# A recurrent layer's tables and sums laid out anew on one core: stacked power tables, folded coefficients, sums in PSUM

### What is the reference?

```python
h = rmsnorm(x, g0)
dt = exp(log_dt)[:, None]; zr, zi = lr * dt, li * dt
a_r, a_i = exp(zr) * cos(zi), exp(zr) * sin(zi)
coef_r = ((a_r - 1) * lr + a_i * li) / (lr*lr + li*li)
coef_i = (a_i * lr - (a_r - 1) * li) / (lr*lr + li*li)
bb_r, bb_i = coef_r * br - coef_i * bi, coef_r * bi + coef_i * br
# for every token: state = a * state + bb . u          (complex, per group)
# y = c_r . state_r - c_i . state_i + d_skip * h
g = gelu(y)
z = g @ w_glu                                          # (256,1024) @ (1024,2048)
mix = z[:, :1024] * sigmoid(z[:, 1024:])
```

### What was edited?

The 64 groups are reordered on the host, which also tiles the parameters, so that each is one DMA. A half of the partitions holds the real part and the other the imaginary part of a stacked table, whose phase is shifted by a per-partition constant ahead of one sine; negative powers are no longer made. The coefficients (`coef`) are multiplied into power tables of 8 x 64 (`wx`, `wy`) instead of into B. GpSimd makes no products. For `ca`, VectorE makes both products and the sum; for the input side it makes the two products, TensorE turns each, and the chunk sums add them in PSUM. The taps are made for all four row groups of TensorE, for each group two matmuls (rows as they are, and shifted by 16 columns) plus one against the identity that adds the skip term, and the shifting DMAs move 32 rows each. The output side now comes ahead of the input side. Turning by the phase and the scan go by quarters, the swapped copy of the sums comes from a second transpose, and the outputs of a step and from the state add up in PSUM. ScalarE copies them, TensorE turns them, and GELU is applied to the turned values; the DMA back to token rows is gone. The GLU weights' loads wait for other stages, and their rows are taken interleaved.

```diff
             sp.wait_ge(sem("toep_zero"), 1)
             for half in range(2):
-                sp.wait_ge(sem("taps_ready"), NB // 2 * (half + 1))
-                gs = slice(half * (G // 2), (half + 1) * (G // 2))
-                for m in range(STEP):
-                    sp.dma_start(toep[CH * m:CH * (m + 1), gs, CH * m:P],
-                                 taps[half][0:CH, :, 0:P - CH * m]).then_inc(sem("toep_in"), 16)
+                sp.wait_ge(sem("taps_copied"), 2 * (half + 1))
+                for q in range(4):
+                    for pair in range(4):
+                        rows = slice(2 * CH * pair, 2 * CH * (pair + 1))
+                        width_of = P - 2 * CH * pair
+                        dst = toep[rows].rearrange("p (k q) n -> p q k n", q=4)[:, q]
+                        sp.dma_start(dst[:, half * NK // 2:(half + 1) * NK // 2, P - width_of:P],
+                                     taps[2 * CH * q:2 * CH * (q + 1), half * NK // 2:(half + 1) * NK // 2, 0:width_of])\
+                            .then_inc(sem("toep_in"), 16)
...
-            sp.wait_ge(sem("toep_in"), 16 * 2 * STEP)
-            for n in (2, 3):
-                glu(n)
-            sp.wait_ge(sem("states_ready"), 1)
-            for n in (0, 1):
-                glu(n)
-
...
-            for n in range(4, len(GLU_ORDER)):
...
+            sp.wait_ge(sem("taps_made"), 4)
+            glu(0)
+            sp.wait_ge(sem("sums_T"), 4)
+            glu(1)
+            sp.wait_ge(sem("y_made"), 4)
+            for n in range(2, len(GLU_ORDER)):
                 glu(n)
...
-            pool.wait_ge(sem("iotas"), 3 + HALF)
-            pool.wait_ge(sem("r8_ready"), 1)
-            chain(nc.gpsimd.tensor_tensor(sin_c, bcast_last(small[:, 6, :], NC), bcast_mid(iota_c[:, 0:NC], G),
-                                          ALU.mult))
...
-            pool.wait_ge(sem("tables_ready"), 1)
-            for b in range(2 * NB):
-                g = slice((b % NB) * GB, (b % NB + 1) * GB)
...
-                left, right, n = (bbi, yy2, STEP) if b < NB else (ci, yy, STEP + 1)
...
-                nc.gpsimd.tensor_tensor(
-                    dst, left[:, g, :].rearrange("p g (o i) -> p g o i", o=1).broadcast_to([P, GB, n, CH]),
-                    right[:, :, g].rearrange("p n (g o) -> p g n o", o=1).broadcast_to([P, GB, n, CH]),
-                    ALU.mult).then_inc(sem("product"), 1)
...
+            pool.wait_ge(sem("skip_in"), 16)
+            rows = dI[0:2 * CH]
+            nc.gpsimd.affine_select(out=rows, in_=rows, compare_op=ALU.is_equal, fill=0.0, base=0,
+                                    pattern=[[0, G], [-1, 2 * CH]], channel_multiplier=1).then_inc(sem("dI_ready"), 1)
...
+            for b in range(4):
+                if b == 1:
+                    trig(sin_c, sin_c, cos_c, cos_c, CYCLE, "phi_ready", "turn_ready", halves[:, 3:4])
+                act.wait_ge(sem("taps_made"), b + 1)
+                nc.scalar.activation(taps[:, 4 * b:4 * b + 4, :], ps[:, b, :].rearrange("p (k n) -> p k n", n=P),
+                                     ACT.Copy).then_inc(sem("taps_copied"), 1)
...
+                for part in range(2):
+                    act.wait_ge(sem("ba_transposed"), 2 * b + part + 1)
+                    if b >= 2 and part == 0:
+                        act.wait_ge(sem("chunk_sums"), b - 1)
+                    nc.scalar.activation(wint[b % 2][part], ps[:, 2 * part:2 * part + 2, :]
+                                         .rearrange("p b (g m) -> p (b g) m", m=P), ACT.Copy)\
+                        .then_inc(sem("wint_ready"), 1)
+                if b >= 3 and b % 2:
+                    sums_of((b - 3) // 2)
+            sums_of(3)
...
+            for j in range(4):
+                act.wait_ge(sem("y_made"), j + 1)
+                nc.scalar.activation(ytok[:, :, 64 * j:64 * j + 64].rearrange("p l (k i) -> p l k i", i=CH),
+                                     ps[:, 4 + j, :].rearrange("p (k l i) -> p l k i", l=STEP, i=CH), ACT.Copy)\
+                    .then_inc(sem("y_copied"), 1)
...
+                for pair in range(2):
+                    nc.scalar.activation(g_half[h][:, 2 * pair:2 * pair + 2, :]
+                                         .rearrange("p q (c l) -> p q c l", l=STEP),
+                                         ps[:, 2 * h:2 * h + 2, :].rearrange("p b (l q c) -> p (b l) q c", q=4, c=NC)
+                                         .rearrange("p l q c -> p q c l")[:, 2 * pair:2 * pair + 2],
+                                         ACT.Gelu_apprx_tanh).then_inc(sem("g_ready"), 1)
...
-            dve.wait_ge(sem("mag_ready"), 2)
-            dve.wait_ge(sem("trig_ready"), 2)
-            chain(TT(cosn, cosn, mag, ALU.mult))
-            chain(TT(sinn, sinn, mag, ALU.mult))
-            re, im = slice(0, 64), slice(64, P)
-            up, down = slice(0, STEP + 1), slice(STEP + 1, NPOW)
-            chain(nc.vector.tensor_copy(xx[re], cosn[re, up, :]))
...
-            chain(nc.vector.tensor_copy(yy2[im], cosn[im, down, :]))
...
-            TT(cross, br, fi, ALU.mult).then_inc(sem("cross_ready"), 1)
-            chain(TT(bbr, br, fr, ALU.mult))
-            chain(TT(tmpb, bi, fi, ALU.mult))
-            chain(TT(bbr, bbr, tmpb, ALU.subtract))
...
+            chain(TT(cfi, t1, den, ALU.mult))
+            dve.wait_ge(sem("trig_ready"), 2)
+            chain(TT(xx, xx, mag, ALU.mult))
+            chain(TT(yy, yy, mag, ALU.mult))
+
+            fr, fi = bcast_mid(cfr, STEP), bcast_mid(cfi, STEP)
+            for dst, first, second, op in ((wx, xx, yy, ALU.add), (wy, yy, xx, ALU.subtract)):
+                own, other = angx[:, 0:STEP, :], wtmp
+                chain(TT(own, first[:, 0:STEP, :], fr, ALU.mult))
+                chain(TT(other, second[:, 0:STEP, :], fi, ALU.mult))
+                for n in range(STEP):
+                    last = TT(dst[:, STEP - 1 - n, :], own[:, n, :], other[:, n, :], op)
+                chain(last)
...
+            dve.wait_ge(sem("bc_in"), 16)
+            dve.wait_ge(sem("bstk_zero"), 1)
+            mid = bstk[:, :, CH:2 * CH]
+            btmp = ctmp[0][:, 0:G * CH].rearrange("p (g i) -> p g i", i=CH)
+            chain(TT(mid, br, bcast_last(wx[:, STEP - 1, :], CH), ALU.mult))
+            chain(TT(btmp, bi, bcast_last(wy[:, STEP - 1, :], CH), ALU.mult))
+            TT(mid, mid, btmp, ALU.add).then_inc(sem("bstk_ready"), 1)
+            dve.wait_ge(sem("bstk_ready"), 1)
+
+            for b in range(NB):
...
+                other = ctmp[b % 2].rearrange("p (g n i) -> p g n i", n=NPOW, i=CH)
+                TT(ca[:, g], wide_i(cr[:, g, :], NPOW), wide_n(xx[:, :, g]), ALU.mult)
+                chain(TT(other, wide_i(ci[:, g, :], NPOW), wide_n(yy[:, :, g]), ALU.mult))
+                TT(ca[:, g], ca[:, g], other, ALU.add).then_inc(sem("ca_ready"), 1)
+                if b == 3:
+                    dve.wait_ge(sem("phi_rounded"), 1)
+                    TT(sin_c, sin_c, cos_c, ALU.subtract).then_inc(sem("phi_ready"), 1)
...
+            for b in range(NB):
+                g = slice(b * GB, (b + 1) * GB)
+                for part, (left, right) in enumerate(((br, wx), (bi, wy))):
...
-                        dve.wait_ge(sem("ba_transposed"), b - 1)
...
-                chain(TT(dst, left[:, g, :].rearrange("p g (o i) -> p g o i", o=1).broadcast_to([P, GB, n, CH]),
-                         right[:, :, g].rearrange("p n (g o) -> p g n o", o=1).broadcast_to([P, GB, n, CH]),
-                         ALU.mult))
-                dve.wait_ge(sem("product"), b + 1)
-                TT(dst, dst, prod[b % 2][:, 0:GB * n * CH].rearrange("p (g n i) -> p g n i", n=n, i=CH),
-                   ALU.add).then_inc(sem("summed"), 1)
-            dve.wait_ge(sem("summed"), 2 * NB)
+                        dve.wait_ge(sem("ba_transposed"), 2 * (b - 2) + part + 1)
+                    TT(prod[b % 2][part], wide_i(left[:, g, :], STEP), wide_n(right[:, :, g]), ALU.mult)\
+                        .then_inc(sem("product"), 1)
 
             chain(nc.vector.tensor_copy(decay, bcast_last(m8, NC)))
             chain(nc.vector.memset(decay[:, :, 0:1], 0.0))
...
+            for j in range(4):
+                dve.wait_ge(sem("sums_T"), j + 1)
+                TT(quarter(bsum, j), of_bank(j), quarter(cos_c, j), ALU.mult)
+                chain(TT(quarter(state, j), of_bank(4 + j), quarter(sin_c, j), ALU.mult))
+                chain(TT(quarter(bsum, j), quarter(bsum, j), quarter(state, j), ALU.add))
+                nc.vector.tensor_tensor_scan(quarter(state, j).rearrange(flat), quarter(decay, j).rearrange(flat),
+                                             quarter(bsum, j).rearrange(flat), 0.0, ALU.mult, ALU.add)\
+                    .then_inc(sem("scanned"), 1)
+            dve.wait_ge(sem("toep_in"), 16 * 2 * 16)
             chain(nc.vector.memset(sprev[:, :, 0:1], 0.0))
-            dve.wait_ge(sem("turn_ready"), 2)
...
+            for j in range(4):
```

(222 more changed lines are left out.)

228 lines of the change are left out of this document (71 added, 157 removed).

### Where does the old version spend its time?

One profiled execution on the slowest core, in us unless ns is written; L12 is line 12 of the kernel. 1 busy time (PEld: TensorE's weight loads), 2 busy tenths in 40 slices (PEclk: granted clock), 3 DMA queues, 4 the chain that ended last, 5 costly groups with the idle time before them and its releaser, 6 DMA issues.

```text
span 1788.4 us, 20486 instructions
## 1 busy us (share of the span) xinstructions
PE 1597.7 (89%) x7570; PEld 1305.9 (73%) x7571; DVE 1250.1 (70%) x923; ACT 972.3 (54%) x762; POOL 84.5 (5%) x66
## 2 busy tenths in 40 slices
PE   1465989998987899999899999999999999999996
PEld 1343768886876788888688788788788788787884
DVE  7996454455565354454588788888888887888885
ACT  5242444344554244433576676676677677676673
POOL 5660000000000000000000000000000000000000
PEclk9886989998998699999999999999999999999998
DMA  5027735653533055555599799899899899899890
GB/s 121 1 44 206 247 132 174 200 191 130 165 118 106 14 193 178 194 190 171 196 374 375 274 372 360 291 363 342 310 378 334 309 373 338 310 373 328 328 372 36
DMA packets 189410, 425.29 MB, mean 238 GB/s; under 512 B 15376, under 2 KB 18448, under 8 KB 189328
## 3 DMA queue, kind: packets, MB, share of 16 engines
q1 hardware_dynamic: 188640, 421.99, 67.8%
q0 software_dynamic: 720, 2.62, 0.4%
HBM read 419.08 MB, written 1.05 MB: 235 GB/s over the span
## 4 chain that ended last, share of the span: by engine, by line
PE 81%; DVE 10%; issue 4%; ACT 3%; SPq 1%; DMA 1%; DVEq 0%; POOL 0%; ACTq 0%; POOLq 0%
PE ps L1201 25%; PE ps L1203 25%; PE ps L1202 25%; PE ps L1231 2%; PE ps L1455 2%; ACT high L532 1%; DVE s_ring L886 1%; DVE s_ring L882 1%; DVE s_work L886 1%; SPq L341 1%; PE ps L1533 1%; DVE s_work L882 1%; DVE xn L990 1%; DVE mix L1175 1%; DVE x L992 1%
## 5 line engine op out<-in xcount | busy, mean ns | idle before, releaser
L922 DVE TENSOR_TENSOR low<-raw,high 128x2048 fp32r<-128x2048 f32 x393 | 895.8, 2291 | 360.4 <-ACT high L532 359.9
L532 ACT ACTIVATE high<-raw 128x2048 fp32r<-128x2048 f32 x393 | 752.4, 1917 | 353.9 <-PE ps L1203 332.2
L1201 PE MATMUL ps<-high,xT_hi 128*128 128x512 f32 x1376 | 550.9, 400 | 29.1 <-DVE mix L1175 13.8
L1203 PE MATMUL ps<-high,xT_lo 128*128 128x512 f32 x1376 | 543.7, 395 | 0.0
L1202 PE MATMUL ps<-low,xT_hi 128*128 128x512 f32 x1376 | 543.2, 395 | 0.0
L1201 PEld LDWEIGHTS ps<-high,xT_hi 128*128 128x128 f32 x1376 | 262.8, 191 | 89.8 <-issue 23.1
L1203 PEld LDWEIGHTS ps<-high,xT_lo 128*128 128x128 f32 x1376 | 263.0, 191 | 56.4
L1202 PEld LDWEIGHTS ps<-low,xT_hi 128*128 128x128 f32 x1376 | 263.4, 191 | 53.2
L1201 PE MATMUL ps<-high,hidT_hi 128*128 128x512 f32 x592 | 232.6, 393 | 2.6 <-DVE hidT_lo L940 2.6
L1202 PE MATMUL ps<-low,hidT_hi 128*128 128x512 f32 x592 | 231.5, 391 | 0.0
L1203 PE MATMUL ps<-high,hidT_lo 128*128 128x512 f32 x592 | 231.4, 391 | 0.0
(11 more groups left out here) (275 smaller groups left out, 904.3 us busy)
## 6 DMA issues: line engine op xcount, KB each, us to landing
raw<-in_moe_w SPq DMA_DIRECT2D x336, 1024.0 KB, 5.8
raw<-in_ffn_w SPq DMA_DIRECT2D x31, 1024.0 KB, 5.1
raw<-in_s_w_glu SPq DMA_DIRECT2D x8, 1024.0 KB, 9.9
raw<-in_w_kv SPq DMA_DIRECT2D x8, 1024.0 KB, 5.0
raw<-in_w_q SPq DMA_DIRECT2D x4, 1024.0 KB, 5.0
raw<-in_w_o SPq DMA_DIRECT2D x4, 1024.0 KB, 5.1
raw<-in_ffn_w SPq DMA_DIRECT2D x4, 512.0 KB, 4.5
gain_a<-in_norms POOLq DMA_DIRECT2D x3, 512.0 KB, 4.0
```

What stands on the lines that cost most here:

```text
L532: nc.scalar.activation(high[:, n % SPLIT, :], raw[:, n % RING, :], ACT.Copy)\
L922: TT(low[:, n % SPLIT, :], raw[:, n % RING, :], high[:, n % SPLIT, :].bitcast(F32), ALU.subtract)\
L1201: mm(out, left[0], right[0], start=first, stop=False)
L1203: return mm(out, left[1], right[0], start=False, stop=last)
```

### How long did it take before?

| | us |
|---|---|
| median of 3 runs | 1787.7 (1787.66 to 1788.3) |
| profiled execution's own time | 1790.14 |
| its span | 1788.4 |
| PE busy | 1597.7 (89%) |
| DVE busy | 1250.1 (70%) |
| ACT busy | 972.3 (54%) |
| POOL busy | 84.5 (5%) |
| mean granted TensorE clock | 0.949 |

### What did the forecast say?

A chain mostly of VectorE was taken to bound the kernel up to 175.4 us, then TensorE. Terms of 103, 13, 8 and 5 us put the GLU product near 129 us, 46 us earlier: 1742 us, range 1728 to 1759.

### Faster or slower?

New time over old: 1.0264, so slower.

The changed kernel took 1834.19 us (1833.05 to 1836.18, 4 runs) against 1787.68 us before: a ratio of 1.0264, with a 95% interval of 1.0246 to 1.0281. It is 46.5 us slower. The profiled spans are 1830.6 and 1788.4 us, 42.2 us apart.

What follows compares the result with a forecast made beforehand.

Steps and rivals of the forecast that it cites:

- That everything gained ahead of the first GLU matmul arrives whole at the end: From the GLU product on: TensorE limits and is unchanged, so the 46 us gained ahead come off the end.
- That the taps, at 170 ns each, lag 3 us behind the tables: Tap matmuls ahead of the input side: 192 instead of 128, at 170 ns each, may lag the tables; 3 us added.
- The removal of GpSimd's products: VectorE's chain ahead of the GLU product: without GpSimd's work, 1152 elements take 1.37 us instead of 3.05, 1024 take 1.22.
- the eight tables with the phase work: Output tables: eight of three operations at 4.1 us each, 33 us, plus about 4 us of phase and rope work.
- the input side: Input products, 20 us on VectorE, paced by TensorE's 128 transposes and chunk sums, about 27 us; 27 taken.
- scan and turning by quarters: Behind the input side, ahead of the GLU product: about 13 us.
- the second turn: Behind scan and turning by quarters, ahead of the last outputs: 8 us.
- the last steps up to the GLU product: Last outputs, transposes, GELU and split just ahead of the GLU product: 5 us.
- The named way to the other side: Half-clock TensorE paces both table stages, GLU weights come late: 55 us more, about 1797 us; chance of slower 0.02.

### Why was the prediction wrong?

The forecast was 1742 us, the measurement 1834.19. Two causes explain 86 of the 92 us between them: a stall far behind the change that no step of the forecast looked for (taking it away gave 44.8 us), and tap matmuls that held the input side up for 42 us more than it allowed (putting them in another order gave a further 41.3 us).

**The main cause of the measured outcome is ScalarE's expert loop, shifted by 20 instructions.** The forecast said that the change leaves everything behind the GLU product alone. It does in the source, but the layer's new code has 20 more ScalarE instructions ahead of the loop over experts, which moved it from place 342 to place 362 in ScalarE's stream. At the ends of the loop's 7 rounds, 6 jumps back and the exit, ScalarE then stood still for up to 8.8 us instead of up to 0.8 (52.1 us in all instead of 4.9), the weight split and the expert's sum came that much later, and TensorE waited: behind 873 us the same 874 us of TensorE's work took 937 instead of 895 us. It was shown both ways. With 20 idle increments of a semaphore put on ScalarE and nothing else, the kernel before took 1838.29 us instead of 1788.34; with 84 of them, which move the loop to place 426, 1787.82. The changed kernel with 64 increments, at place 426 too, took 1789.35 instead of 1834.19. The stall comes with transfers: the second instruction queue carried 46 and 47 packets in the two programs with the stall, and 17 or 18 in the others. Between 856 and 1640 us the two had 30 packets of 8 KB each, 5 for each of the 6 jumps back, which is 41 KB a jump; the kernel before had none there, nor had it with 84 increments or the changed kernel with 64. That reads as instructions fetched anew at every jump back in the programs with the stall, and in no other.

The Trainium skill, page "Runtime: NRT & Kernel Launch", section "Instruction fetch mechanics", states that each engine streams instructions in 16 KiB blocks of 256, and that a taken branch to a target outside the present two-block window must fetch it before it goes on. These runs agree in that whether a loop of 320 instructions stalls and fetches depends on where it starts; the 41 KB for each jump are two and a half such blocks. Which places are bad does not follow from it yet: by the counts above all three loops, 342 to 661, 362 to 681 and 426 to 745, lie in the same two blocks, 256 to 767. Only with more instructions ahead of them in the engine's own stream would one of them reach into a third block, and no run here shows how many there are.

**That everything gained ahead of the first GLU matmul arrives whole at the end** is the step that failed by the stall. There was little to arrive as well: the changed layer gained 3.3 us there (172.0 against 175.4 us). The first sum into the residual behind the GLU came 4.7 us earlier and the next one 4.5 us, but at 873 us, the first expert's sum, both kernels stand alike. Between 500 and 600 us the granted clock was 0.77 against 0.82; whether that took it was not tested. Without the stall the step held: when the taps were reordered on top of the 64 increments, the GLU product began 43.6 us earlier than with the increments alone, and the kernel took 41.3 us less.

**That the taps, at 170 ns each, lag 3 us behind the tables** is the term of the sum that was mis-sized. The row before showed 128 matmul records and 21.7 us, but the kernel has 64 taps there: such an fp32 matmul leaves two records, so that one tap cost 340 ns. The new layer has 192 such matmuls, each with two records, at 394 ns on average: 75.6 us, 1.18 us for each of the 64 groups. They all stand one behind another in the trace, also where the next one goes to another 32 columns of the array. The tables ended at 72.2 us (the last began at 70.8 and took 1.4), and TensorE came to the input side at 117.5 only, 45 us later and not 3. With the three matmuls of four groups interleaved, in turn over the four quarters of the array's columns, the same 192 kept pace with the tables, TensorE came to the input side at 75.5 us, 3.3 us behind the last table, and the kernel took 1748.09 us instead of 1789.35. That the order is the cause is shown; whether it is the turn over the quarters or the rarer change to the third matmul, which uses 32 rows of the array instead of 128, is not.

The Trainium skill, page "TensorE: Matmul & The Clock Gate", section "Why this matters for your kernels", says that a single matmul on 32 rows takes as long as one on 128, that the gain is in running tiles concurrently, and that matmuls on few columns are the symmetric case. The trace agrees: from 124 to 141 us a record of the chunk sums, on 32 columns of the array, took 277 ns, and one of the transposes, on all 128, 276 ns.

**The removal of GpSimd's products** went as forecast. A VectorE operation of 1152 elements took 1.27 to 1.37 us, where the adds had taken 3.05 on average, and the output tables began at 37.0 us against an estimate of 34. With the loop moved and the taps reordered, the eight tables with the phase work took 35.2 us (37 forecast), the input side 27.7 us (27), scan and turning by quarters 12.9 us (13), the second turn 8.3 us (8), and the last steps up to the GLU product 5.7 us (5). The GLU product then began at 131.2 us, where 129 was forecast, and the kernel took 1748.09 us, 6 us more than the 1742.

**The named way to the other side**, at a chance of 0.02, was TensorE at half clock pacing both table stages with three tap matmuls for each group and twice the transposes, and GLU weights that come late: 55 us more and 1797 us. Its first half came true. TensorE was at 1.2 GHz, half clock, through all the taps: a record of 128 columns took 421 ns there, as records did in the kernel before where the granted clock was 0.50 (415 ns), against 273 ns where it was 1.00. It had been busy for 3.7 of the first 41 us, and its clock was full from 123.35 us, 5.9 us after transposes that use the whole array had begun. The rest did not come: the input side took 26.5 us, 27 was forecast, and the GLU weights were in time, as the first sum behind the GLU came 4.7 us earlier than before. So the layer ended at its old length, and without the stall the kernel took 1789.35 us. What the half clock cost is an estimate: in the run with the reordered taps the matmuls of four groups took 0.74 us at full clock and 1.22 us at half, and by that ratio the 75.6 us would be about 46 us at full clock, a lag of some 15 us instead of 45. No run tested it.

**What stays open:** which other places of the loop stall. Place 362 stalls and 426 does not, each in both kernels, and 342 does not in the kernel before; no other was tried. For the taps, it is open what in the order lets four groups run at a time, and what the half clock cost.

### What carries over to other kernels?

When code is added ahead of a hardware loop, compare the loop's own waits put down to "issue" and the packets of the instruction queues before and after: a stall at each jump back can outweigh the change, and a few idle instructions that shift the loop show it in one run and may remove it. Small matmuls on a quarter of the array's columns do not run side by side by themselves: look in the trace whether they overlap, and if not, try another order of the same matmuls. Before a row's mean is multiplied by a count, check how many records one operation of the source leaves. Before a printed clock of 1.00 is believed, check it against the length of a matmul record whose clock is known.

### What did the runs show of the hardware that was not expected?

- Twenty semaphore increments on an idle ScalarE, with nothing else changed, cost 50 us; 84 cost nothing (1838.29, 1787.82 and 1788.34 us for 20, 84 and none).
- The stall has up to 8.8 us for each jump back and shows as "issue", beside 5 packets of 8 KB in the instruction queue for each.
- Sixty-four increments where ScalarE had work to do cost 4.07 us.
- TensorE stayed at half clock through 75.6 us of back-to-back matmuls on 32 of its 128 columns (421 ns for a record, 273 ns at full clock), while the profile printed 1.00 for want of a clock record.
- The 192 tap matmuls took 75.6 us in groups of three for one quarter of the array; in turn over the quarters, at the same half clock, they followed VectorE's tables, and the kernel became 41.3 us faster.
